# Attention head by head, and the second layer's output, norm and routing in one block piped by token tile

### Which function is being tuned?

```python
qx = apply_rope(da_queries(hx, w_qkv), cos, sin)             # 8 heads x 2 x 64
kx, vx = da_keys_values(hx, w_qkv); kx = apply_rope(kx, cos, sin)
kc, vc = da_keys_values(hc, w_qkv)
s = einsum('bqhcd,bkhcd->bchqk', q, k) * 64 ** -0.5          # 512 keys
p = softmax(s); pd = p[:, 0] - lam * p[:, 1]
o = einsum('bhqk,bkhe->bqhe', pd, v)
yx = (rms_norm(o, subln_g) * (1 - lam_init)).reshape(...) @ w_out
x = x + m_lat[2] * rms_norm(yx, norm_g[1])
tok = rms_norm(x, norm_g[2]) * (1 + m_lat[4]) + m_lat[3]
scores = sigmoid(tok @ router_w); biased = scores + router_b
# best 4 of 8 groups by their two best, then the best 6 experts of 64
gates = scores[top_e] / sum(scores[top_e]) * 2.5
routed = sum of gates * swiglu(tok, expert)                  # 64 experts
shared = swiglu(tok, sh_gate, sh_up, sh_down)
```

### Which lines change?

The attention's units are reordered: the projections of a head are interleaved, in parts, with the scores, transposes and values of the head before it. The banks of PSUM are laid out anew for that (two for projections and values, one for the rotation, four for scores, one for transposed weights). Its block ends after the normed output is transposed (`oT`), and it loads the router's and the shared expert's weights ahead. `modulate` and `route` go; a new block `out_and_route` computes w_out, residual, norm, logits, selection and the scatter of one tile after the other. The shared expert's product with its down weights moves to the start of the experts' block.

```diff
     def sync(sp):                                    # attention
         ...
         sp.wait_ge(raw_done, UNITS)
         norm_rows_load(sp, m, 1, 1, 1, m.rows_in)
+        router(sp)
+        shared(sp)
+        sp.wait_ge(m.router_in, 32)
+        sp.wait_ge(m.sh_in, 48)
+        sp.wait_ge(w_out_in, 32)
+        sp.wait_ge(m.rows_in, 32)
     def tensor(pe):
-        for a in range(2 * HEADS + 3):
-            if a < 2 * HEADS:
-                scores(a)
-            if 0 <= a - 2 < 2 * HEADS:
-                turn_weights(a - 2)
-            if a >= 3:
-                values(a - 3)
+        for hd in range(HEADS + 1):
+            a0, a1 = 2 * hd - 2, 2 * hd - 1
+            if hd >= 2:
+                values(a1 - 2)
+            if hd < HEADS:
+                ...
+                project(2 * hd, range(0, 4))
+            if hd:
+                rotate(2 * hd - 1)
+            if hd < HEADS:
+                project(2 * hd, range(4, KC))
+            if hd:
+                scores(a0)
+            if hd < HEADS:
+                ...
+                project(2 * hd + 1, range(0, 4))
+            if hd:
+                scores(a1)
+            if hd < HEADS:
+                project(2 * hd + 1, range(4, 6))
+            if hd:
+                turn_weights(a0)
+            if hd < HEADS:
+                project(2 * hd + 1, range(6, KC))
+                ...
+                rotate(2 * hd)
+            if hd:
+                values(a0)
+                turn_weights(a1)
+        values(2 * HEADS - 1)
         ...
-        for qt in range(2):
-            pe.wait_ge(oT_out, qt + 1)
-            for n in range(2):
-                for k in range(KC):
-                    mm = pe.matmul(m.ps[:, 4 + 2 * qt + n, :], oT[:, k, qt * P:(qt + 1) * P], value_weights(m)[:, n, k, :], start=(k == 0), stop=(k == KC - 1))
-            mm.then_inc(y_done, 1)
     def scalar(act):
+        for hd in range(HEADS + 1):
+            a0, a1 = 2 * hd - 2, 2 * hd - 1
+            if hd >= 2:
+                output_copy(a1 - 2)
+            if hd < HEADS:
+                raw_copy(2 * hd)
+            if hd:
+                exps(a0)
+                exps(a1)
+                weights_copy(a0)
+            if hd < HEADS:
+                raw_copy(2 * hd + 1)
+            if hd:
+                output_copy(a0)
+                weights_copy(a1)
     def vector(dve):
+        for hd in range(HEADS + 1):
+            if hd:
+                rope(2 * hd - 1)
+                for a in (2 * hd - 2, 2 * hd - 1):
+                    maxima(a)
+                    weights(a)
+            if hd < HEADS:
+                rope(2 * hd)
-def route(nc, m, io, r):
+def out_and_route(nc, m, io, r):
             def _(sp):
+                sp.dma_start(G[:], m.MOD[1, 0, 2, :].partition_broadcast(P)).then_inc(gate_in, 16)
                 ...
+                sp.wait_ge(y_done, nt)
+                for n in range(2):
                     expert_load(sp, m, io, r, n, n)
+                sp.wait_ge(h_done, nt)
+                sp.wait_ge(logits_done, nt)
+                expert_load(sp, m, io, r, 2, 2)
                 sp.wait_ge(tabled, 16 * TOPK * nt)
             def _(pool):
+                for t in range(nt):
+                    pool.wait_ge(row_ready, t + 1)
+                    for k in range(TOPK):
+                        pool.indirect_dma_start(out=m.TAB, ...)
             def _(pe):
+                for t in range(nt):
+                    for n in range(2):
+                        for k in range(KC):
+                            if (t, n, k) == (1, 1, 3):
+                                turn(0)
+                            mm = pe.matmul(m.ps[:, 2 * t + n, :], oT[:, k, t * P:(t + 1) * P], w_out[:, n, k, :], start=(k == 0), stop=(k == KC - 1))
+                    mm.then_inc(y_done, 1)
+                pe.wait_ge(m.router_in, 32)
+                logits(0)
+                turn_logits(0)
+                turn(1)
+                pe.wait_ge(ones_done, 3)
+                places(0)
+                logits(1)
+                turn_logits(1)
+                ...
+                shared_up(0, 0)
+                shared_up(0, 1)
+                places(1)
+                ...
+                shared_up(1, 0)
+                shared_up(1, 1)
             def _(act):
+                y_norm(0)
+                x_norm(0)
+                turned_copy(0)
+                y_norm(1)
+                scores(0)
+                x_norm(1)
+                turned_copy(1)
+                scores(1)
             def _(dve):
+                residual(0)
+                dve.wait_ge(m.rows_in, 32)
+                modulated(0)
+                residual(1)
+                groups(0)
+                modulated(1)
+                select(0)
+                groups(1)
+                select(1)
+                shared_mid(0)
+                counts()
+                gates()
+                shared_mid(1)
 def experts(ctx, nc, m, io, r):
         if nt <= 2:
             sp.wait_ge(gathered[0], 16)
+            sp.wait_ge(sh_y, nt)
             expert_load(sp, m, io, r, SHARED, SHARED)
     def tensor(pe):
-        for t in range(nt if nt > 2 else 0):
+        for t in range(nt):
             ...                                      # the shared expert's down product
 def build(nc, io):
         moe_then_attention(nc, m, io, r)
-        modulate(nc, m, io, "m11", 1, 1, range(2), True, shared_weights(m, io, 1))
-        recycle(nc, m, (m.sh_in, m.router_in))
+        recycle(nc, m, (m.sh_in, m.router_in, m.rows_in))
         moe_then_out(nc, m, io)
```

More of the change, by code:

```diff
@@ L412, in norm_rows_load @@
         eng.dma_start(B[:, s, :], m.MOD[layer, s, 3 * half, :].partition_broadcast(P)).then_inc(done, 16)
[L415 to L483, removed]
-                    for k in range(KC):
-                        mm = pe.transpose(m.ps[:, 2 * (i % 2) + k // 4, (k % 4) * P:(k % 4 + 1) * P], hp[:, i % 2, k * P:(k + 1) * P], m.ident[:])
-                    mm.then_inc(turned, 1)
@@ L1162, in attention @@
     o_sq, o_std, o_rec, o_norm, oT_done, oT_out = (s(f"att_{n}") for n in ("o_sq", "o_std", "o_rec", "o_norm", "oT_done", "oT_out"))
-    y_done, y_sq, y_std, y_rec, y_scaled, x_done = (s(f"att_y{n}") for n in ("_done", "_sq", "_std", "_rec", "_scaled", "_x"))
-    x_sq = s("att_x_sq")
     m.rows_in = s("m11_rows_in")
     UNITS = 2 * HEADS
-    CONSTS = 16 * 6
+    CONSTS = 16 * 5
+    router, shared = shared_weights(m, io, 1)
     def sync(sp):
@@ L1224, in turn_weights @@
             for t in range(TT):
-                mm = pe.transpose(m.ps[:, 6, t * P:(t + 1) * P], p0[:, a % 2, t * P:(t + 1) * P], m.ident[:])
+                mm = pe.transpose(m.ps[:, 7, t * P:(t + 1) * P], p0[:, a % 2, t * P:(t + 1) * P], m.ident[:])
             mm.then_inc(pT_done, 1)
@@ L1323, in vector, with rope @@
             dve.tensor_reduce(ls[:, i:i + 1], lj[:, i * QK:(i + 1) * QK], AX.X, ALU.add).then_inc(lam_sum, 1)
-        for u in range(UNITS):
+        dve.wait_ge(lam_exp, 1)
+        dve.tensor_tensor(nlam[:], le[:, 1:2], le[:, 0:1], ALU.subtract).then_inc(lam_step, 1)
+        dve.wait_ge(lam_step, 4)
+        dve.tensor_scalar(nlam[:], nlam[:], -lam_init, None, ALU.add).then_inc(lam_step, 1)
+        dve.wait_ge(lam_step, 5)
+        def rope(u):
             hd, is_k = u // 2, u % 2
@@ L1437, in moe_then_out @@
         r = moe_memory(nc, ctx, m, 1, 2)
-        r.shared = m.hT[:].rearrange("p a b -> p (a b)")
+        flat = m.kT[:].rearrange("p h n -> p (h n)")
+        r.shared, r.shh = flat, flat[:, 2 * D:3 * D].rearrange("p (f n) -> p f n", f=2)
         r.xg = sb("xg", [P, UNROLL, D])
-        route(nc, m, io, r)
+        out_and_route(nc, m, io, r)
         r.xT = sb("xT", [P, 2, KC, P])
@@ L1463, in sb @@
         def sb(name, shape, dt=F32):
-            return ctx.enter_context(nc.sbuf_tensor(f"{L}r_{name}", shape, dt))
-        lt = sb("lt", [NE, nt * P])
-        tri = sb("tri", [P, P], BF16)
-        ones = sb("ones", [P, P], BF16)
-        empty = sb("empty", [P, ROWS * NE * 2 // P], I32)
-        Q = sb("Q", [P, nt, NE])
-        pick = sb("pick", [P, TOPK, nt, NE])
-        rowf = sb("rowf", [P, TOPK, nt])
-        row = sb("row", [P, TOPK, nt], I32)
-        shs, shu, shh = (sb(n, [P, 2, 512]) for n in ("shs", "shu", "shh"))
@@ L1484, in route @@
-        keep = sb("keep", [P, nt, NE])
-        cnt = sb("cnt", [1, NE])
-        mxc = sb("mxc", [1, 1])
-        ge = sb("ge", [1, 4])
-        npf = sb("npf", [1, 1])
-        s = m.sem
-        ones_done, logits_done, scored = (s(f"{L}_{n}") for n in ("rones", "logits", "scored"))
-        chain, sel_done, pos_done, route_done = (s(f"{L}_{n}") for n in ("rchain", "sel", "pos", "routed"))
-        filled, row_done, tabled = (s(f"{L}_{n}") for n in ("filled", "row", "tabled"))
-        keep_step = s(f"{L}_keep_step")
@@ L1495, in route @@
-        empty_done = s(f"{L}_empty")
-        lt_out, lt_turned = s(f"{L}_lt_out"), s(f"{L}_lt_turned")
```

(195 more changed lines are left out.)

255 lines of the change are left out of this document (69 added, 186 removed).

### Where does the old version spend its time?

One profiled execution on the slowest core, in us unless ns is written; L12 is line 12 of the kernel. 1 busy time (PEld: TensorE's weight loads), 2 busy tenths in 40 slices (PEclk: granted clock), 3 DMA queues, 4 the chain that ended last, 5 costly groups with the idle time before them and its releaser, 6 DMA issues. The chain is left out here.

```text
span 1862.9 us, 27679 instructions
## 1 busy us (share of the span) xinstructions
PE 1497.4 (80%) x7171; PEld 718.6 (39%) x7172; DVE 902.5 (48%) x1946; ACT 436.0 (23%) x890; POOL 360.1 (19%) x596
## 2 busy tenths in 40 slices
PE   5998897987997777887838998865977778878782
PEld 1334335543443333333314564533433333333331
DVE  1797246654654444545426026534544454544454
ACT  3022232121122222112214104520222222222222
POOL 1011023332122222222100000004322222222211
PEclk7999999898998889998968999987998998999897
DMA  8847755499999999999878200046999999999995
GB/s 340 320 173 272 268 178 227 164 381 384 388 379 381 392 382 382 366 366 386 317 259 326 90 0 23 1 168 247 383 403 398 411 395 379 373 405 392 372 357 189
DMA packets 108518, 559.63 MB, mean 300 GB/s; under 512 B 20720, under 2 KB 22304, under 8 KB 52654
## 3 DMA queue, kind: packets, MB, share of 16 engines
q1 hardware_dynamic: 86838, 515.53, 71.7%
q0 software_dynamic: 19200, 37.90, 6.2%
q10 hardware_dynamic: 2424, 5.53, 0.8%
HBM read 543.57 MB, written 32.10 MB: 309 GB/s over the span
## 5 line engine op out<-in xcount | busy, mean ns | idle before, releaser
L1772 PE MATMUL ps<-W,moe_xT 128*64 128x256 f32 x1984 | 283.7, 432 | 115.4 <-issue 72.3
L1855 DVE STREAM_TRANSPOSE att_qT<-att_v 32x256 f32<-32x256 f32 x616 | 268.1, 435 | 63.8 <-issue 48.4
L1772 PE MATMUL ps<-W,att_qT 128*64 128x256 f32 x1632 | 234.5, 433 | 73.9 <-issue 54.7
L1855 DVE STREAM_TRANSPOSE moe_xT<-moe_xg 32x256 f32<-32x256 f32 x528 | 229.7, 435 | 72.1 <-issue 49.8
L1772 PEld LDWEIGHTS ps<-W,moe_xT 128*64 128x64 f32 x1984 | 146.8, 148 | 252.4 <-issue 199.4
L1772 PEld LDWEIGHTS ps<-W,att_qT 128*64 128x64 f32 x1632 | 121.2, 149 | 186.2 <-issue 143.7
L1873 DVE TENSOR_TENSOR att_tmp<-att_tmp,ps 128x256 f32<-128x256 f32 x64 | 27.0, 421 | 236.7 <-ACT att_tmp L1898 236.5
L1873 DVE TENSOR_TENSOR moe_hf<-moe_sl,ps 128x256 f32<-128x256 f32 x64 | 26.9, 421 | 227.2 <-ACT moe_sl L1898 227.1
L1775 PE MATMUL ps<-W,att_qT 128*128 128x512 f32 x208 | 107.9, 664 | 19.4 <-issue 10.4
L1820 PE MATMUL ps<-W,moe_hfT 128*64 128x512 f32 x496 | 116.9, 592 | 3.0 <-issue 3.0
L1820 PE MATMUL ps<-W,att_pdT 128*64 128x512 f32 x408 | 96.5, 594 | 0.0
(11 more groups left out here) (347 smaller groups left out, 1640.3 us busy)
## 6 DMA issues: line engine op xcount, KB each, us to landing
W<-in_moe_w_gate SPq DMA_DIRECT2D x128, 1024.0 KB, 13.6
W<-in_moe_w_up SPq DMA_DIRECT2D x128, 1024.0 KB, 25.5
W<-in_moe_w_down SPq DMA_DIRECT2D x128, 1024.0 KB, 20.9
W<-in_ada_w SPq DMA_DIRECT2D x48, 1024.0 KB, 6.9
W<-in_da_w_qkv SPq DMA_DIRECT2D x6, 2048.0 KB, 10.4
W<-y_scratch SPq DMA_DIRECT2D x12, 1024.0 KB, 14.9
W<-in_cf_w_in SPq DMA_DIRECT2D x3, 2048.0 KB, 24.7
W<-y_scratch SPq DMA_DIRECT2D x12, 512.0 KB, 5.4
```

What stands on the lines that cost most here:

```text
L1772: mm = pe.matmul(up_bank(s)[j * SMALL:(j + 1) * SMALL, :, 0, :], xT[:, s % 2, k, 0:SMALL], up_weights(s, k)[:, :, j, :], start=(k == 0), s ...
L1855: last = dve.transpose(xT[p * BLK:(p + 1) * BLK, s % 2, :, t * BLK:(t + 1) * BLK], xg[t * BLK:(t + 1) * BLK, s, :].rearrange("t (k p) -> t ...
```

### What were the times without the change?

| | before |
|---|---|
| time, median of 3 runs (lowest to highest) | 1862.35 us (1858.76 to 1866.22) |
| the profiled execution's own time | 1864.64 us |
| its span | 1862.9 us |
| TensorE busy, mean granted clock | 1497.4 us (80%), 0.906 |
| VectorE busy | 902.5 us (48%) |
| ScalarE busy | 436.0 us (23%) |
| DMA, mean over the span | 300 GB/s |

### What did the forecast say?

It took the stretch up to layer 1's first expert as one serial chain, the experts behind it as transfer-bound; -2 + 1.5 - 7.5 - 2.5 = -10.5 us gave 1852 us, 1837 to 1866 in 8 of 10 cases.

### What happened to the run time?

The changed kernel takes 1856.43 us (median of 20 runs, 1852.13 to 1859.12), the kernel before 1859.89 us in the 20 runs beside it. The two medians lie 3.5 us apart. The profiled execution took 1856.98 us, its span is 1855.2 us.

A forecast was written before the change was run, and what follows sets the result against it.

The forecast's parts named there:

- The attention, forecast at 2 us of gain: Attention: interleaving hides 7 us of TensorE's gaps, against some 6 us for the last head and waits; sum -2 us, 6 either way.
- a dip of the clock that was to go: Edges of the attention's head loop: interleaving was also to hide the clock dip there; no size given.
- The cost of the new block's edge: Attention to output block: w_out starts some 4 us later, as both output tiles must be transposed and a block ends first.
- The row numbers of the expert table: Routing: last row numbers 1 to 2 us later, from more small VectorE instructions and tile 1's places waiting; +1.5 in the sum.
- Half of the 12 row scatters hidden: End of routing: only 6 of 12 scatters remain behind the last row numbers, -7.5 us.
- A warmer TensorE at the first expert: Start of experts: the shared down product keeps TensorE at work, so the first expert starts at a higher clock, 2 to 3 us.
- One to one at the end: First query projection to layer 1's first expert: a serial chain, transfers nearly idle; its gain or loss shows fully at the end.
- The way to a slower kernel that the forecast named: Attention: TensorE waits 3 us at each of eight heads and 10 in the last, +27 instead of -2, 1881 us.

### Why the prediction came near, and which step failed

The forecast was 1852 us, 10.5 us below the 1862.35 us that the kernel before took in three runs; measured were 1856.43 us, 4.5 us less (3.0 to 5.8) than the kernel before in the 20 runs beside it. In those it took 1859.89 us, so 2.5 us of the nearness in time come from the other set of runs and not from the change. The main cause of the measured outcome is that the change has two halves of opposite sign. The new block for output, norm and routing alone (old attention kept) was 8.6 us faster than the kernel before (5.8 to 11.4); the head-by-head attention alone was 4.5 us slower (2.0 to 6.7). That the forecast came as near as it did is in part luck: a loss where it had a gain, in the attention, was hidden by a gain where it had a loss, in the block behind it.

- **The attention, forecast at 2 us of gain: this step failed, and its sign with it.** The forecast let interleaving hide 7 us of TensorE's gaps, and took off 6 us for the last head and about a microsecond of waits at each of eight heads. By these terms that is a loss of 7 us, and the one term more, a dip of the clock that was to go, had no size; the sum of -2 us did not follow from them. The traces have each term, from the first query projection to the first transpose of the normed attention output; this stretch grew from 148.2 to 153.1 us. The gaps that interleaving removed were 11.0 us. At seven heads TensorE waits 0.78 us each for ScalarE's copy of the transposed softmax weights, 5.5 us. The last head, with no projection to fill its chain, leaves 8.8 us of idle TensorE (1.38, 3.88, 2.74 and 0.78). That is 3.2 us more idle time, and 1.8 us come on top because TensorE's own work took longer (135.1 against 133.3 us): 5.0 us. With the product of each head's second tile with the values moved behind the first half of the next head's query projection, the stretch fell by 3.0 us, from 153.1 to 150.2 us, and the kernel to 1850.33 us; so the waits at the heads are one real part of the loss. That the last head, run with nothing beside it, is the rest is read from the trace; it was not removed in a run.
- **The cost of the new block's edge, forecast at w_out (the output projection) starting 4 us later: right in kind.** w_out starts 7.7 us later, of which 5.0 us are the attention's. With the old attention kept, it starts 2.8 us later.
- **The row numbers of the expert table, forecast 1 to 2 us later: the moment came out, the term did not.** The last row numbers are ready 1.0 us later, counted from the first projection. But the forecast's sum counted the attention apart, and the attention's 5.0 us lie ahead of this moment; from the first transpose of the attention output the row numbers come 4.0 us earlier (63.7 against 67.6 us), and with the old attention kept they come 5.3 us earlier, counted from the first projection. So the new block gained 4 to 5 us where the forecast let it lose 1.5, and this hid most of the attention's loss.
- **Half of the 12 row scatters hidden, forecast at 7.5 us: right.** The last scatter starts 6.8 us earlier, though the last row numbers come 1.0 us later: 7.8 us between the two.
- **A warmer TensorE at the first expert, forecast at 2 to 3 us: too much.** The shared expert's down product had itself to run at a granted clock of 0.50 at first and took 10.0 us, where it took 7.1 us in the old routing block. From the load of the table to the first expert's matmul it is 13.8 us, against 13.4 us before. From there to the third expert's first matmul it is 12.1 us, against 12.7 us; the first 48 matmuls took 7.3 us, against 8.0 us. The two stretches together measured 0.2 us of gain, not 2.5.
- **One to one at the end: borne out in sign, not to the microsecond.** The experts start 6.3 us earlier and the time fell by 4.5 us. With the old attention kept it was 12.5 us and 8.6 us; with the new attention alone, 3.8 us later and 4.5 us slower; with the values moved behind half a projection, 9.1 us and 9.9 us. Nor did transfers stand nearly idle all along, as the forecast had it: in the kernel before, the DMA engines are at two tenths or less only in slices 23 to 26 of the 40 (slice 22 is at eight), and at four and six tenths in the next two, where the weights of the shared expert and of the first experts load. In the six profiled executions the stretch from the first expert's matmul to the end is between 566.9 and 573.1 us long, with no order that follows the variants. Whether some 2 us are given back there, say by the fourth expert's weights, which now wait for the shared down product, stays open. Counted from the first projection the first of these transfers is issued only 3.0 us earlier than before, and 9.3 us earlier with the old attention kept, which is nearer to the measured 4.5 and 8.6 us than the first expert's start is; but with the values moved behind half a projection it is issued 5.9 us earlier, farther from 9.9 us than its 9.1. With 2 MB of them loaded early the kernel took 1854.96 us, which is not told apart from the 1856.43 us without.

The way to a slower kernel that the forecast named, waits of TensorE at each head and in the last, is the one that acted in the attention: at 0.78 us a head and 8.8 us in the last, not 3 and 10. With the new block's gain beside it, the kernel as a whole did not get slower.

### What carries over to other kernels?

Before a serial pair of stages is interleaved, add up the idle time of the fuller engine in both: it was 11.0 of 148.2 us here, and with that engine's own work unchanged no more can be won, while every place where it, in order, has a product right behind the transposes that feed it over another engine costs a wait (0.78 us a head). The last unit of an interleaved loop has nothing beside it; its chain of waits is exposed once, 8.8 us here. The new block paid 8.6 us; the part of it that lets one tile's row scatters run while the next tile's rows are computed is 7.8 us by the trace, and was not run alone. When one change has both a loss and a gain, run the halves apart.

### What did the runs show of the hardware that was not expected?

Behind the last head's idle time TensorE's work ran at the lower clock. The matmuls of one tile's values take 1.13 us in the loop and 2.05 us in the last head, as TensorE's timeline of the changed kernel shows (start, duration, instruction, idle before it):

```profile
1173.26 1.13 PE L1156 MATMUL ps<-att_v,att_pdT 128*128 128x128 f32 x8 [0.78 <-ACT att_pdT L1228]
1174.23 0.60 PE L1121 MATMUL ps<-kT,att_rot 128*128 128x256 f32 x2
1176.21 1.99 PE L1137 MATMUL ps<-kT,att_qT 64*128 64x512 f32 x8 [1.38 <-DVE kT L1287]
1182.08 0.66 PE L1145 MATMUL ps<-ident,att_p 128*128 128x128 f32 x4 [3.88 <-DVE att_p L1298]
1185.47 2.05 PE L1156 MATMUL ps<-att_v,att_pdT 128*128 128x128 f32 x8 [2.74 <-ACT att_pdT L1228]
1187.31 1.06 PE L1145 MATMUL ps<-ident,att_p 128*128 128x128 f32 x4
1189.15 2.05 PE L1156 MATMUL ps<-att_v,att_pdT 128*128 128x128 f32 x8 [0.78 <-ACT att_pdT L1228]
```

Between 1178 and 1185 us TensorE had little to do; the granted clock is 0.68 from 1180 to 1190 us and 0.50, that is 1.2 GHz, from 1190 to 1200 us. The Trainium skill, in "TensorE: Matmul & The Clock Gate", section "What's actually happening", says that a gate passes half of the clock's pulses unless recent work has released it. These lines agree with it, 2.05 us against 1.13 us.

w_out then starts at 0.59 from 1200 to 1205 us, and the last ten of its 64 matmuls start 25.8 us after the first. With the old attention in front of the new block they start 24.4 us after it, and w_out has a granted clock of 1.00 from its first stretch on. The first 54 of w_out, in the changed kernel and then with the old attention in front:

```profile
1201.22 24.84 PE L1515 MATMUL ps<-W,hT 128*128 128x512 f32 x54 [2.55 <-PEq L98]
```

```profile
1196.09 23.41 PE L1471 MATMUL ps<-W,hT 128*128 128x512 f32 x54 [2.55 <-PEq L98]
```

With the new attention in front of the old blocks, the last head waits for the same things (8.3 us), yet the granted clock is 0.84 from 1190 to 1195 us, and its very last values and w_out behind them lose almost nothing:

```profile
1191.90 1.13 PE L1228 MATMUL ps<-att_v,att_pdT 128*128 128x128 f32 x8 [0.78 <-ACT att_pdT L1309]
...
1200.31 28.30 PE L1284 MATMUL ps<-W,hT 128*128 128x512 f32 x64
```

There w_out took 28.3 us, against 28.1 us in the kernel before. So the very last values took 0.9 us less in that trace than in the changed kernel's, and w_out lost 0.2 us in place of 1.4, which is most of the 2.4 us by which the whole change's first expert starts later than its two halves add up to. It is one execution of that variant, and why its clock came back earlier is not shown.

Transfers that idle engines could carry were not free: with 2 MB of weights in flight beside the last row scatters, the load of the table was issued 5.4 us after the last scatter had started, and 2.1 us after it without them. The Trainium skill, in "DMA: Bandwidth & Descriptors", section "Queues, rings and completion order", says that each DMA engine takes turns between the queues it has work for, a packet at a time. The run agrees in kind, with these two numbers, and does not show the turns themselves.
